# A hybrid decoder layer on eight cores: another order of the prefix, and all low parts of splits on VectorE

## The chip, the cores and the metric

One Trainium2 chip. The program runs on 8 cores, one instruction stream for all, each core with data of its own and no exchange between them. The time is that of the slowest core, in device microseconds (us); lower is better. PE is TensorE, ACT ScalarE, DVE VectorE, POOL GpSimd; SP is the queue that issues all DMAs here.

## The reference

One layer of a decoder on a prompt of 1024 tokens and 8 sampled sequences of 8 tokens, model width 1024, in float32:

```python
proj = u @ w_in                              # 1024 -> q 256, k 256, v 512, g 512, z 16, x_rg 512, g_rg 512
log_a = log_sigmoid(z_lr @ gla_w_gate + gla_b_gate) / 16
o, s_new = gla_chunked(q, k, v, log_a, s_gla)         # S_t = diag(a_t) S_{t-1} + k_t^T v_t ; o_t = q_t S_t
y_gla = rms_norm(o) * silu(g_gla)
xc, buf_new = causal_conv(x_rg, conv_buf, rg_conv_w, rg_conv_b)      # width 4, per channel
r, i = sigmoid(block(xc, w_a) + b_a), sigmoid(block(xc, w_x) + b_x)
a = exp(-8 * softplus(-lam) * r);  u = sqrt(1 - a*a) * (i * xc);  h_t = a_t*h_{t-1} + u_t
y_rg = hs * gelu(g_rg)
y = concatenate([y_gla, y_rg]) @ w_out
x = LN(alpha*x + y);  x = LN(alpha*x + (silu(x @ w_gate) * (x @ w_up)) @ w_down)
```

The states that the two recurrences leave are outputs as well.

## The kernel before

Each core owns 128 prompt tokens and one sampled sequence (W = 136 columns). To have the states in front of its own tokens it computes, in the prefix, the keys and the recurrent input for all T = 1032 columns of its stream (896 tokens before its own, padded with zeros where there are none). Everything lies with features on the 128 partitions and tokens along the free axis, in NCH = 3 chunks of 344 columns.

**Splits.** The prefix's matmuls run on float32r operands, so that each float32 operand is split in two: the high part is a copy rounded by ACT (hi, xh, xc_h, kdt_h), the low part is what a subtract leaves (lo, xl, xc_l, kdt_l). A product takes three matmuls: high x high, high x low, low x high (L508 to L510 for the projections, L555 to L557 for the gates, L586 to L588 for the state). High parts are made by ACT: tile_highs (L849) and gate_highs (L929). Low parts of x and of the keys' transposes are made by DVE, those of the weight tiles (tile_lows, L408) and of the gates' input (gate_lows, L439) by POOL.

**Units of the prefix.** A unit is one tile of 128 output columns of w_in times one chunk: 8 x 3 matmuls (`unit`, L487). Tile -1 is the gate's rank-16 input z, tiles 0 to 5 are two key tiles and four recurrent blocks: `KEY_TILES, XR_TILES = [0, 2], [1, 3, 4, 5]` (L77). Units 0 to 5 are z and tile 0, units 6 to 8 tile 1, and so on to unit 20. Unit u goes to PSUM bank u mod 4 and waits until ACT has read unit u - 4 (`read`, L851). Tiles 6 to 12 are tokens of x, for the state products. Raw tiles come by DMA into a ring of three slots (L327 to L338); a slot is asked for again when the last unit of its tile is done. Tiles 8 to 11 go into columns of x that are no longer wanted.

**Recurrent block c** (0 to 3): conv on DVE (rg_conv, four instructions, L1149 and L1152); high part on ACT, low part; three gate products on PE (`gates(c, j)`), each of 6 matmuls into banks 4 and 5, each waiting until ACT has made the tanh of the one before (rg_tanh, L919 and L920, semaphore gates_read); rg_decays on ACT (tanh and exp); rg_decay on DVE (five instructions, L1162 to L1172); rg_root on ACT (sqrt, with a table load of its own); rg_scan on DVE (L1177 to L1190).

**Keys.** z gives by the low-rank products (L539) the decays: cum on ACT, abs, exp and ln there (soft), then on DVE the minimum (L1196), two scans (L1199), be (L1201) and een (L1206); ACT makes the exponentials (L954 to L959), DVE multiplies (kd, L1213), PE transposes (turn_kd), ACT and DVE split (kdt_highs, L933; kdt_lows, L1218), and seven groups of 24 state products (state_products) follow, accumulated in four banks. The state itself (L648), the own tokens' projections (L659), attention, output projection, norms and feed-forward stand behind that, and the change touches none of them, but for the place of rg_root(3) in ACT's list.

**What sets the order.** Every engine's instructions are written out in a list by hand and run strictly in that order; engines meet only at semaphores. So what stands behind a waiting instruction on its engine waits too. The lists of SP start at L356, of POOL at L394, of PE at L594, of ACT at L867 and L947, of DVE at L1099 and L1192. The stream of the later weights (44 loads of 1 MB through 8 slots, `piece`, L340) starts when the last unit is done.

Of the kernel before, what the change touches and what calls it, by code (L numbers as in the profile page):

```python
# [23 lines left out]
F32 = mybir.dt.float32  # L24
# [5 lines left out]
P = 128  # L30
# [46 lines left out]
KEY_TILES, XR_TILES = [0, 2], [1, 3, 4, 5]  # L77
# [37 lines left out]
M_BANKS = [(len(UNITS) + i) % 4 for i in range(4)]  # L115

# [13 lines left out]
def build(nc, xt, xn, xo, zw_in, wt, stream, par_in, gw_in, wgate_in, mask_in, state_in,  # L130
          y_out, st_out_d, sp_out, ss_out):
    with ExitStack() as ctx:
# [6 lines left out]
        def size(shape):  # L139
            return -(-4 * int(np.prod(shape[1:])) // 32) * 32  # L140
# [7 lines left out]
        def new(name, shape, dt=F32):  # L148
            return at(name, shape, region(size(shape)), dt)
# [57 lines left out]
        cum = new("cum", [P, 2, T])  # L207
# [3 lines left out]
        R_SOFT = region(max(size([P, 2, T]), 2 * size([P, XW])))  # L211
# [11 lines left out]
        xc_h = [at(f"xc_h{c}", [P, XW], o, F32R) for c, o in enumerate((t2_at, t2_at + XB, R_SOFT, R_SOFT))]  # L223
        xc_l = [at(f"xc_l{c}", [P, XW], o, F32R) for c, o in enumerate((t1_at, t1_at + XB, R_SOFT + XB, R_SOFT + XB))]

# [96 lines left out]
        def _(sp):  # L322
# [69 lines left out]
        def _(pool):  # L392
# [12 lines left out]
            def tile_lows(n):  # L405
                b = tile_slot(n)
                pool.wait_ge(tile_high, n + 1)
                pool.tensor_tensor(lo[b][:, :, :], raw[b][:, :, :], hi[b][:, :, :].bitcast(F32),  # L408
                                   ALU.subtract).then_inc(tile_low, 1)

# [14 lines left out]
            tile_lows(1)  # L425
# [3 lines left out]
            tile_lows(2)  # L429
# [51 lines left out]
        def _(pe):  # L481
# [129 lines left out]
            turn_kd(4)
            turn_kd(5)
            unit(16)
            turn_kd(6)
            for j in range(NCH):
                unit(17 + j)
                gates(1, j)
            unit(20)
            gates(2, 0)
            for t in range(NT - 1):  # L620
                state_products(t, range(4))
                if t < 2:
# [215 lines left out]
        def _(act):  # L838
# [41 lines left out]
            read(1)  # L880
            for i in range(sum(X_CUTS[:2]), sum(X_CUTS)):
                x_highs(i)
# [3 lines left out]
            act.wait_ge(par_loaded, 16)  # L886
            step(act.activation(e0[:, :], pa(PA_LAM, 4), ACT.Abs))
            act.activation(e0[:, :], e0[:, :], ACT.Exp, scale=-1.0).then_inc(lam_ready, 1)
            for u in range(2, 6):
                read(u)  # L890
            tile_highs(2)
            read(6)
# [6 lines left out]
            act.wait_ge(lowrank_read, 2 * NCH)  # L899
            step(act.activation(soft[:, :, :], cum[:, :, :], ACT.Abs))  # L900
            read(7)
            act.activation(soft[:, :, :], soft[:, :, :], ACT.Exp, scale=-1.0).then_inc(exp_done, 1)
            read(8)
            act.wait_ge(exp_done, 1)
            act.activation(soft[:, :, :], soft[:, :, :], ACT.Ln, bias=1.0).then_inc(soft_ready, 1)
            act.wait_ge(gw_loaded, 16)
            act.activation(gw_h[:, :, :, :], gw[:, :, :, :], ACT.Copy).then_inc(gw_high, 1)
            tile_highs(3)

# [13 lines left out]
            def gate_highs(c):  # L923
                act.wait_ge(conv_ready, c + 1)
                if c == 2:
                    act.wait_ge(kd_turned, NT)
# [19 lines left out]

            read(9)  # L947
            gate_highs(0)
            read(10)
            tile_highs(4)  # L950

# [8 lines left out]
            read(11)  # L960
            act.wait_ge(proj_read, 12)
            act.activation(qk[:, 2:4, :], key[:, :, PRE:T], ACT.Copy).then_inc(exp_ready, 1)
            read(12)
            rg_tanh(0, 0)
            read(13)
            rg_tanh(0, 1)
            kdt_highs(0)
            kdt_highs(1)
            read(14)
            rg_tanh(0, 2)  # L970
            kdt_highs(2)
            kdt_highs(3)
            rg_decays(0)
            tile_highs(5)
            read(15)
            kdt_highs(4)
            kdt_highs(5)
            gate_highs(1)
            read(16)
            rg_root(0)  # L980
            kdt_highs(6)
            read(17)
            rg_tanh(1, 0)
            tile_highs(6)
            read(18)
            rg_tanh(1, 1)
            tile_highs(7)
            gate_highs(2)
            read(19)
            rg_tanh(1, 2)  # L990
            rg_decays(1)
            tile_highs(8)
            tile_highs(9)
            read(20)
            rg_tanh(2, 0)
            tile_highs(10)
            rg_tanh(2, 1)
            tile_highs(11)
            rg_root(1)
            rg_tanh(2, 2)  # L1000
            gate_highs(3)
            rg_decays(2)
            tile_highs(12)
            rg_tanh(3, 0)
            rg_tanh(3, 1)

            act.wait_ge(gates_done, 4 * NCH)
# [4 lines left out]
            rg_root(2)  # L1012
            rg_tanh(3, 2)
            rg_decays(3)
# [20 lines left out]
            for n in range(2):  # L1035
                own_reads(n)
            rg_root(3)
            for n in range(2, 7):
                own_reads(n)
# [50 lines left out]
        def _(dve):  # L1090
# [26 lines left out]
            for i in range(sum(X_CUTS[:2]), sum(X_CUTS)):  # L1117
                x_lows(i)
            split_z(1)

# [54 lines left out]
            def rg_scan(c):  # L1175
# [34 lines left out]
            dve.wait_ge(ex_ready, 1)  # L1210
            dve.wait_ge(proj_read, 12)
            for p in range(2):
                ins = dve.tensor_tensor(kd[:, p, :], key[:, p, 0:PRE], soft[:, p, 0:PRE], ALU.mult)  # L1213
            ins.then_inc(kd_ready, 1)

# [5 lines left out]
            for t in range(4):  # L1221
                kdt_lows(t)
            rg_conv(1)
            kdt_lows(4)
            kdt_lows(5)
            rg_decay(0)
            kdt_lows(6)
            rg_conv(2)
            rg_scan(0)
            rg_decay(1)  # L1230
            rg_conv(3)
            rg_scan(1)
            rg_decay(2)
            rg_scan(2)
            rg_decay(3)
# [249 lines left out]
```

## Time and profile before

| | us |
|---|---|
| three runs, median | 337.55 (337.44 to 339.78) |
| span of the profiled execution, slowest core | 336.6 (cores 334.4 to 336.6) |
| median of the runs less that span | 0.95 |
| PE busy | 305.9 (91%) |
| DVE busy | 161.7 (48%) |
| ACT busy | 125.9 (37%) |
| POOL busy | 68.5 (20%) |

The span runs from the first to the last instruction. Durations of single instructions come from that one execution. A "<-" behind an idle time names what ended it. Busy time of PE counts a matmul from its issue to its modelled end, so that neighbours overlap; the step from one start to the next is the better price.

### The profile page before, as it was taken

The page shows a single profiled execution, that of the slowest core. Times are in us where ns is not written, and L with a number is a line of the kernel's source. Part 1 is how long each engine was busy: PE and PEld are TensorE (multiplying, and loading weights), DVE is VectorE, ACT ScalarE, POOL GpSimd, SP SyncE. Part 2 cuts the span into 40 slices and gives each one's busy share as a digit, 9 for nine tenths or more (in the row PEclk, how much of TensorE's full clock was granted, in tenths as well). Part 3 has the DMA queues.
Part 4 walks back from the last instruction along what each step waited for, and adds up shares of the span by engine and source line. Part 5 has one row for each costly group of instructions (what it writes and reads, how often), then busy time and mean ns, then how long its engine had stood idle before and what let it go on. Part 6 is the DMA issues. An engine that isn't in the chain of part 4 may idle for free.

```text
span 336.6 us, 5469 instructions; the slowest of 8 cores (334.4 to 336.6 us)
## 1 busy us (share of the span) xinstructions
PE 305.9 (91%) x2344; PEld 299.7 (89%) x2344; DVE 161.7 (48%) x251; ACT 125.9 (37%) x220; POOL 68.5 (20%) x60
## 2 busy tenths in 40 slices
PE   7898898949979779699999999999999999999990
PEld 6797898949879779699899999999999999999990
DVE  1667149922999999959764367110001001000215
ACT  4655576074646574476327515100100002000103
POOL 3008009900518671600000122000000000010202
PEclk9999799969997959999999999999999999999998
DMA  6998010101023793495735676788888888870001
GB/s 149 292 302 244 3 63 12 53 1 62 0 70 119 241 289 157 134 298 196 248 127 181 239 278 231 256 301 272 267 302 298 257 285 293 296 261 25 2 0 66
DMA packets 12680, 60.33 MB, mean 179 GB/s; under 512 B 1664, under 2 KB 3952, under 8 KB 7024
## 3 DMA queue, kind: packets, MB, share of 16 engines
q1 hardware_dynamic: 12656, 59.99, 54.7%
q8 instruction: 18, 0.29, 0.4%
q14 instruction: 6, 0.05, 0.0%
HBM read 59.15 MB, written 0.84 MB: 178 GB/s over the span
## 4 chain that ended last, share of the span: by engine, by line
PE 54%; DVE 27%; ACT 7%; issue 4%; DMA 4%; SPq 3%; ACTq 0%; DVEq 0%
PE ps L783 23%; PE ps L826 12%; PE ps L659 5%; DVE xc L1152 5%; DMA raw<-wt 4%; PE ps L775 3%; SPq L325 3%; DVE cum L1199 3%; DVE hs L1186 2%; PE ps L509 1%; PE ps L508 1%; DVE t L1181 1%; DVE hs_own L1187 1%; DVE cum L1196 1%; PE ps L510 1%
## 5 line engine op out<-in xcount | busy, mean ns | idle before, releaser
L783 PE MATMUL ps<-x,slot 128*128 128x136 f32 x672 | 78.1, 279 | 0.4 <-ACT x L1073 0.4
L783 PEld LDWEIGHTS ps<-x,slot 128*128 128x128 f32 x672 | 77.9, 190 | 0.6 <-ACT x L1073 0.6
L508 PE MATMUL ps<-xh,hi 128*128 128x344 f32 x144 | 48.0, 333 | 1.7 <-POOL lo L408 1.7
L509 PE MATMUL ps<-xl,hi 128*128 128x344 f32 x144 | 47.3, 329 | 0.0
L510 PE MATMUL ps<-xh,lo 128*128 128x344 f32 x144 | 47.0, 327 | 0.0
L408 POOL TENSOR_TENSOR lo<-raw,hi 128x1024 fp32r<-128x1024 f32 x12 | 37.0, 3087 | 33.6 <-ACT hi L849 33.6
L826 PE MATMUL ps<-hid,slot 128*128 128x136 f32 x352 | 41.3, 279 | 0.0
L826 PEld LDWEIGHTS ps<-hid,slot 128*128 128x128 f32 x352 | 41.0, 190 | 0.0
L1389 DVE TENSOR_TENSOR hid<-sl,ps 128x136 f32<-128x136 f32 x21 | 6.2, 296 | 68.6 <-PE ps L783 68.2
L1085 ACT ACTIVATE sl<-ps 128x136 f32<-128x136 f32 x21 | 6.0, 284 | 67.4 <-PE ps L783 67.4
L508 PEld LDWEIGHTS ps<-xh,hi 128*128 128x128 f32 x144 | 28.4, 197 | 2.3 <-issue 1.3
L463 POOL TENSOR_TENSOR part_sum<-res 128x136 f32<-128x136 f32 x2 | 0.9, 470 | 134.7 <-DVE res L1321 134.7
L509 PEld LDWEIGHTS ps<-xl,hi 128*128 128x128 f32 x144 | 28.3, 197 | 0.0
L510 PEld LDWEIGHTS ps<-xh,lo 128*128 128x128 f32 x144 | 28.2, 196 | 0.0
L659 PE MATMUL ps<-x_own,slot 128*128 128x136 f32 x224 | 27.5, 281 | 0.6 <-ACT v L1020 0.6
L659 PEld LDWEIGHTS ps<-x_own,slot 128*128 128x128 f32 x224 | 26.5, 190 | 1.4 <-ACT v L1020 0.8
L1065 ACT ACTIVATE sqr<-cen 128x136 f32<-128x136 f32 (+1 forms) x12 | 4.0, 354 | 51.5 <-DVE cen L1332 51.4
L555 PE MATMUL ps<-xc_h,gw_h 128*128 128x346 f32 (+1 forms) x24 | 9.3, 387 | 13.0 <-ACT t L920 11.6
L1152 DVE SCALAR_TENSOR_TENSOR xc<-xr,par,xc 128x1036 f32<-128x1036 f32 x12 | 19.6, 1632 | 0.4
L555 PEld LDWEIGHTS ps<-xc_h,gw_h 128*128 128x128 f32 x24 | 5.1, 214 | 14.5 <-ACT t L920 12.5
L586 PE MATMUL ps<-kdt_h,hi 128*128 128x256 f32 x56 | 16.6, 296 | 0.0
L587 PE MATMUL ps<-kdt_l,hi 128*128 128x256 f32 x56 | 16.5, 295 | 0.0
(238 smaller groups left out, 493.6 us busy)
## 6 DMA issues: line engine op xcount, KB each, us to landing
slot<-stream SPq DMA_DIRECT2D x44, 1024.0 KB, 5.8
raw<-xn SPq DMA_DIRECT2D x7, 512.0 KB, 4.2
x_raw<-xt SPq DMA_DIRECT2D x8, 344.0 KB, 8.7
raw<-wt SPq DMA_DIRECT2D x5, 512.0 KB, 6.5
x_raw<-xt SPq DMA_DIRECT2D x8, 172.0 KB, 6.2
x_own<-xo SPq DMA_DIRECT2D x1, 544.0 KB, 17.2
y_out<-res SPq DMA_DIRECT2D x4, 136.0 KB, 1.8
mask<-mask_in SPq DMA_DIRECT2D x1, 518.0 KB, 15.2
```

Of the source, the lines that this page charges most:

```text
L325: sp.dma_start(x_raw[k][:, c, :], xt[k][:, c, :]).then_inc(x_loaded[i], 16)
L408: pool.tensor_tensor(lo[b][:, :, :], raw[b][:, :, :], hi[b][:, :, :].bitcast(F32), ALU.subtract).then_inc(tile_low, 1)
L508: pe.matmul(out, hi[b][:, c, :], xh[k][:, c, :], start=(c == 0), stop=False)
L509: pe.matmul(out, hi[b][:, c, :], xl[k][:, c, :], start=False, stop=False)
L510: return pe.matmul(out, lo[b][:, c, :], xh[k][:, c, :], start=False, stop=(c == KC - 1))
L555: pe.matmul(out, gw_h[:, c, m, :], xc_h[c][:, cols], start=True, stop=False)
L586: pe.matmul(out, hi[b][:, d, :], kdt_h[:, t, :], start=(t == 0 and q == 0), stop=False)
L587: pe.matmul(out, hi[b][:, d, :], kdt_l[:, t, :], start=False, stop=False)
L659: ins = pe.matmul(ps[n % 3][:, 0:W], weight(n * KC + c), x_own[:, c, :], start=(c == 0), stop=(c == KC - 1))
L783: return pe.matmul(ps[2 * m + f % 2][:, 0:W], weight(B_GU + (2 * f + m) * KC + c), x1[:, c, :], start=(c == 0), stop=(c == KC - 1))
L826: ins = pe.matmul(ps[4 + d % 2][:, 0:W], weight(B_DN + b), hid[:, f, :], start=(f == 0), stop=(f == NF - 1))
L1152: ins = dve.scalar_tensor_tensor(out=x[:, :], in0=xr[:, c, j:j + XW], scalar=cw[:, j, c:c + 1], in1=x[:, :], op0=ALU.mult, op1=ALU.add)
```

## The change

KEY_TILES become 3 and 4, XR_TILES 0, 1, 2 and 5. The DMA of par goes ahead of the second part of x, that of gw ahead of mask. All of tile_lows and gate_lows go from POOL's list to DVE's, in places chosen by hand. On PE the three gate products of block c are dealt out between the units of tile c + 2, those of block 3 behind state groups 2 to 4; the transposes of the keys stand between units 18 to 20, the last behind state group 2. A state group t waits for its own kdt_low rather than for all seven. ACT's and DVE's lists are reordered to match; xc_h and xc_l of blocks 2 and 3 lie over cum, no longer over soft. rg_root(3) stands ahead of all reads of own units. No instruction of the computation is left out or added.

```diff
-KEY_TILES, XR_TILES = [0, 2], [1, 3, 4, 5]
+KEY_TILES, XR_TILES = [3, 4], [0, 1, 2, 5]
+KEYS_READ = UNITS.index((KEY_TILES[-1], NCH - 1)) + 1
...
# SBUF
+        R_CUM = region(max(size([P, 2, T]), 2 * size([P, XW])))
+        cum = at("cum", [P, 2, T], R_CUM)
+        R_SOFT = region(size([P, 2, T]))
-        xc_h = [... (t2_at, t2_at + XB, R_SOFT, R_SOFT))]
+        xc_h = [... (t2_at, t2_at + XB, R_CUM, R_CUM))]
...
# SP
-            for i in range(2, len(X_PARTS)):
+            for i in range(2, X_CUTS[0]):
+                x_part(i)
+            sp.dma_start(par[:, :], par_in).then_inc(par_loaded, 16)
+            for i in range(X_CUTS[0], len(X_PARTS)):
                 x_part(i)
             tile(1)
-            sp.dma_start(par[:, :], par_in).then_inc(par_loaded, 16)
             sp.dma_start(wgate[:, :, :], wgate_in).then_inc(wgate_loaded, 16)
             tile(2)
+            sp.dma_start(gw[:, :, :, :], gw_in).then_inc(gw_loaded, 16)
             sp.dma_start(mask[:, :], mask_in.broadcast_to([P, XW])).then_inc(mask_loaded, 16)
-            sp.dma_start(gw[:, :, :, :], gw_in).then_inc(gw_loaded, 16)
...
# POOL: every tile_lows(n) and gate_lows(c) leaves its list; wgate_l and gw_l stay
# PE
-                if t == 0:
-                    pe.wait_ge(kdt_low, NT)
+                pe.wait_ge(kdt_low, t + 1)
...
+            unit(7)
+            unit(8)
+            for c in range(3):
+                for j in range(NCH):
+                    gates(c, j)
+                    unit(9 + NCH * c + j)
+            unit(18)
             turn_kd(0)
             turn_kd(1)
+            unit(19)
             turn_kd(2)
             turn_kd(3)
+            unit(20)
             turn_kd(4)
             turn_kd(5)
+            for t in range(NT):
                 state_products(t, range(4))
+                if 2 <= t < 2 + NCH:
+                    gates(3, t - 2)
+                if t == 2:
+                    turn_kd(NT - 1)
```

ACT's list after the change, from unit 2's read on (abs, exp and ln are the steps of soft; "exps" are L954 to L959; lam are L887 and L888, now behind read 1):

```
read 2, 3; tile_highs 2; read 4, 5, 6; cum x6; gw_h; gate_highs 0; abs; read 7; exp; read 8; ln;
tanh(0,0); read 9; tile_highs 3; tanh(0,1); read 10; gate_highs 1; tanh(0,2); decays 0; read 11; exps;
tanh(1,0); tile_highs 4; read 12; root 0; tanh(1,1); read 13; gate_highs 2; tanh(1,2); decays 1; read 14;
tile_highs 5; tanh(2,0); read 15; tanh(2,1); root 1; read 16; tanh(2,2); decays 2; read 17; qk;
tile_highs 6; read 18; kdt_highs 0, 1; tile_highs 7; read 19; kdt_highs 2, 3; tile_highs 8; read 20;
kdt_highs 4, 5; tile_highs 9; root 2; tile_highs 10; gate_highs 3; tile_highs 11; tanh(3,0); kdt_highs 6;
tile_highs 12; tanh(3,1); tanh(3,2); decays 3; mt x4; root 3; own_reads
```

gate_highs(2) waits for exp_ready 1 instead of kd_turned. DVE's list after the change, from the end of the x lows on:

```
tile_lows 1; split_z 1; lambda chain; split_z 2; conv 0; tile_lows 2; gate_lows 0; conv 1; cum minimum;
gate_lows 1; scans x2; be; een; tile_lows 3; decay 0; conv 2; tile_lows 4; gate_lows 2; scan 0; decay 1;
tile_lows 5; scan 1; kd; tile_lows 6; kdt_lows 0, 1; decay 2; kdt_lows 2, 3; tile_lows 7, 8; conv 3;
gate_lows 3; kdt_lows 4, 5; tile_lows 9, 10; kdt_lows 6; scan 2; tile_lows 11, 12; decay 3
```

Before, DVE's list from there was: split_z 1; lambda chain; split_z 2; conv 0; cum minimum; scans x2; be; een; kd; kdt_lows 0 to 3; conv 1; kdt_lows 4, 5; decay 0; kdt_lows 6; conv 2; scan 0; decay 1; conv 3; scan 1; decay 2; scan 2; decay 3.

## Rows read from the trace of the kernel before

**Rows 1.** The page's first line.

```profile
span 336.6 us, 5469 instructions; the slowest of 8 cores (334.4 to 336.6 us)
```

**Rows 2.** Three stretches: us, busy (x) of each engine, PEclk, DMA share, GB/s.

```profile
0.00:28.00 28.00, 24.33 (x142) 23.43 (x142) 13.46 (x21) 16.20 (x30) 5.38 (x22) 1.00 0.88 246
28.00:147.30 119.30, 101.54 (x629) 99.01 (x628) 93.15 (x88) 65.05 (x98) 51.89 (x21) 0.91 0.33 107
147.30:336.60 189.30, 180.00 (x1577) 177.30 (x1576) 55.04 (x143) 44.69 (x94) 11.19 (x18) 0.99 0.64 215
```

**Rows 3.** Who waited for whom, TensorE, 0 to 162 us: total, times, longest.

```profile
PE ps L555 <- ACT t L920: 11.6, 4, 4.4
```

**Rows 4.** Short stretches behind idle times, same columns.

```profile
8.00:12.00 4.00, 2.54 (x15) 2.21 (x15) 2.40 (x6) 2.78 (x6) 0.00 (x0) 1.00 0.98 273
36.00:40.00 4.00, 4.00 (x18) 3.99 (x17) 0.00 (x0) 3.97 (x7) 0.00 (x0) 0.57 0.00 0
...
101.00:105.00 4.00, 4.00 (x16) 4.00 (x17) 3.96 (x2) 3.11 (x5) 2.69 (x2) 0.57 0.64 249
```

**Rows 5.** TensorE in order of time: start, us, line, what [idle before <- releaser].

```profile
10.58 0.38 PE L502 MATMUL ps<-xh,zw 128*112 128x344 f32 x1 [1.46 <-DVE xl L1096]
...
28.79 0.40 PE L508 MATMUL ps<-xh,hi 128*128 128x344 f32 x1 [0.72 <-POOL lo L408]
...
32.49 0.32 PE L510 MATMUL ps<-xh,lo 128*128 128x344 f32 x1
...
35.02 0.40 PE L539 MATMUL ps<-z,wgate_h 112*128 112x344 f32 x1 [2.21 <-DVE z L1111]
...
100.94 0.43 PE L555 MATMUL ps<-xc_h,gw_h 128*128 128x346 f32 x1 [1.89 <-ACT t L920]
...
112.97 0.28 PE L586 MATMUL ps<-kdt_h,hi 128*128 128x256 f32 x1
...
115.69 0.28 PE L588 MATMUL ps<-kdt_h,lo 128*128 128x256 f32 x1
...
147.28 0.44 PE L648 MATMUL ps<-slot,mt 128*64 128x128 f32 x4
```

**Rows 6.** VectorE in order of time.

```profile
9.04 0.96 DVE L1105 TENSOR_TENSOR lo<-raw,hi 128x768 fp32r<-128x768 f32 x1 [1.02 <-ACT hi L876]
...
46.89 0.82 DVE L1149 TENSOR_SCALAR xc<-xr,par 128x1036 f32<-128x1036 f32 x1 [12.02 <-ACT xr L864]
...
47.75 3.96 DVE L1152 SCALAR_TENSOR_TENSOR xc<-xr,par,xc 128x1036 f32<-128x1036 f32 x3
...
56.18 8.74 DVE L1199 TENSOR_TENSOR_SCAN cum<-m,cum 128x1032 f32<-128x1032 f32 x2
...
64.95 2.19 DVE L1201 TENSOR_SCALAR be<-cum 128x2 f32<-128x2 f32 x1
...
143.06 1.23 DVE L1165 SCALAR_TENSOR_TENSOR tn<-tn 128x1036 f32<-128x1036 f32 x1
...
151.92 2.32 DVE L1186 TENSOR_TENSOR_SCAN hs<-t,t 128x1036 f32<-128x1036 f32 x1
```

**Rows 7.** GpSimd in order of time.

```profile
26.26 2.38 POOL L408 TENSOR_TENSOR lo<-raw,hi 128x1024 fp32r<-128x1024 f32 x1
...
62.71 4.41 POOL L408 TENSOR_TENSOR lo<-raw,hi 128x1024 fp32r<-128x1024 f32 x1
```

**Rows 8.** ScalarE in order of time.

```profile
25.11 1.06 ACT L849 ACTIVATE hi<-raw 128x1024 fp32r<-128x1024 f32 x1 [2.45 <-DMA raw<-wt]
...
27.05 0.45 ACT L859 ACTIVATE key<-ps 128x344 f32<-128x344 f32 x1
...
46.80 1.28 ACT L905 ACT_TABLE_LOAD   x1
...
48.09 1.93 ACT L905 ACTIVATE soft<-soft 128x2064 f32<-128x2064 f32 x1
...
67.17 1.98 ACT L954 ACTIVATE soft<-cum,be 128x896 f32<-128x896 f32 x2 [10.68 <-DVE be L1201]
```

More of the change, by code:

```diff
@@ L222, in build @@
         t1_at, t2_at = R_RG + 2 * XB, R_RG + 4 * XB
-        xc_h = [at(f"xc_h{c}", [P, XW], o, F32R) for c, o in enumerate((t2_at, t2_at + XB, R_SOFT, R_SOFT))]
-        xc_l = [at(f"xc_l{c}", [P, XW], o, F32R) for c, o in enumerate((t1_at, t1_at + XB, R_SOFT + XB, R_SOFT + XB))]
+        xc_h = [at(f"xc_h{c}", [P, XW], o, F32R) for c, o in enumerate((t2_at, t2_at + XB, R_CUM, R_CUM))]
+        xc_l = [at(f"xc_l{c}", [P, XW], o, F32R) for c, o in enumerate((t1_at, t1_at + XB, R_CUM + XB, R_CUM + XB))]
         att = Pack(R_SOFT, size([P, 2, T]))
@@ L880, in _ @@
             read(1)
+            act.wait_ge(par_loaded, 16)
+            step(act.activation(e0[:, :], pa(PA_LAM, 4), ACT.Abs))
+            act.activation(e0[:, :], e0[:, :], ACT.Exp, scale=-1.0).then_inc(lam_ready, 1)
             for i in range(sum(X_CUTS[:2]), sum(X_CUTS)):
@@ L885, in _ @@
             act.activation(wgate_h[:, :, :], wgate[:, :, :], ACT.Copy).then_inc(wgate_high, 1)
[L886 to L890, printed above, removed]
+            read(2)
+            read(3)
             tile_highs(2)
+            read(4)
+            read(5)
             read(6)
@@ L945, in rg_root @@
                 act.activation(tn[b][:, :], tn[b][:, :], ACT.Sqrt, scale=-1.0).then_inc(root_ready, 1)
+            act.wait_ge(gw_loaded, 16)
+            act.activation(gw_h[:, :, :, :], gw[:, :, :, :], ACT.Copy).then_inc(gw_high, 1)
+            gate_highs(0)
+            act.wait_ge(lowrank_read, 2 * NCH)
+            step(act.activation(soft[:, :, :], cum[:, :, :], ACT.Abs))
+            read(7)
+            act.activation(soft[:, :, :], soft[:, :, :], ACT.Exp, scale=-1.0).then_inc(exp_done, 1)
+            read(8)
+            act.wait_ge(exp_done, 1)
+            act.activation(soft[:, :, :], soft[:, :, :], ACT.Ln, bias=1.0).then_inc(soft_ready, 1)
+            rg_tanh(0, 0)
             read(9)
-            gate_highs(0)
+            tile_highs(3)
+            rg_tanh(0, 1)
             read(10)
-            tile_highs(4)
+            gate_highs(1)
+            rg_tanh(0, 2)
+            rg_decays(0)
+            read(11)
             act.wait_ge(be_ready, 1)
@@ L959, in _ @@
             act.activation(eb[:, :, :], cum[:, :, PRE:T], ACT.Exp, scale=1 / 16).then_inc(exp_ready, 1)
-            read(11)
-            act.wait_ge(proj_read, 12)
+            rg_tanh(1, 0)
+            tile_highs(4)
+            read(12)
+            rg_root(0)
+            rg_tanh(1, 1)
+            read(13)
+            gate_highs(2)
+            rg_tanh(1, 2)
+            rg_decays(1)
+            read(14)
+            tile_highs(5)
+            rg_tanh(2, 0)
+            read(15)
+            rg_tanh(2, 1)
@@ L962, in _ @@
+            rg_root(1)
+            read(16)
+            rg_tanh(2, 2)
+            rg_decays(2)
+            read(17)
+            act.wait_ge(proj_read, KEYS_READ)
             act.activation(qk[:, 2:4, :], key[:, :, PRE:T], ACT.Copy).then_inc(exp_ready, 1)
[L963 to L966, printed above, removed]
+            tile_highs(6)
+            read(18)
             kdt_highs(0)
             kdt_highs(1)
-            read(14)
-            rg_tanh(0, 2)
+            tile_highs(7)
@@ L988, in _ @@
[L988 to L1002, printed above, removed]
+            tile_highs(9)
+            rg_root(2)
+            tile_highs(10)
+            gate_highs(3)
+            tile_highs(11)
@@ L1033, in to_tokens @@
                 act.activation(vt[s][0:w, :], ps[5][0:w, :], ACT.Copy).then_inc(tok_ready, 1)
[L1035 to L1038, printed above, removed]
+            for n in range(7):
                 own_reads(n)
@@ L1118, in _, with tile_lows, gate_lows @@
                 x_lows(i)
+            def tile_lows(n):
+                b = tile_slot(n)
+                dve.wait_ge(tile_high, n + 1)
+                dve.tensor_tensor(lo[b][:, :, :], raw[b][:, :, :], hi[b][:, :, :].bitcast(F32), ALU.subtract
+                                  ).then_inc(tile_low, 1)
+            def gate_lows(c):
+                dve.wait_ge(xc_high, c + 1)
+                dve.tensor_tensor(xc_l[c][:, :], xc[c % 2][:, :], xc_h[c][:, :].bitcast(F32), ALU.subtract
+                                  ).then_inc(xc_low, 1)
+            tile_lows(1)
             split_z(1)
@@ L1219, in kdt_lows @@
                                   ).then_inc(kdt_low, 1)
-            for t in range(4):
-                kdt_lows(t)
-            rg_conv(1)
+            tile_lows(3)
+            rg_decay(0)
+            rg_conv(2)
+            tile_lows(4)
+            gate_lows(2)
+            rg_scan(0)
+            rg_decay(1)
+            tile_lows(5)
+            rg_scan(1)
+            dve.wait_ge(ex_ready, 1)
+            dve.wait_ge(proj_read, KEYS_READ)
+            for p in range(2):
+                ins = dve.tensor_tensor(kd[:, p, :], key[:, p, 0:PRE], soft[:, p, 0:PRE], ALU.mult)
+            ins.then_inc(kd_ready, 1)
+            tile_lows(6)
+            kdt_lows(0)
+            kdt_lows(1)
+            rg_decay(2)
+            kdt_lows(2)
+            kdt_lows(3)
+            tile_lows(7)
+            tile_lows(8)
+            rg_conv(3)
+            gate_lows(3)
             kdt_lows(4)
             kdt_lows(5)
-            rg_decay(0)
+            tile_lows(9)
+            tile_lows(10)
             kdt_lows(6)
[L1228 to L1233, printed above, removed]
             rg_scan(2)
+            tile_lows(11)
+            tile_lows(12)
             rg_decay(3)
```

94 lines of the change are left out of this document (13 added, 81 removed).

## The prediction

> **What bounds the kernel now.** I read the page's head first, then three long stretches, then the waits of TensorE (PE), then the four engines in order of time. The span is 336.6 us [rows 1], and PE is the busiest engine in each of three stretches, but not evenly so. From 147.3 on, the stretch that begins with the products of the state [rows 5], PE is busy 180.0 of 189.3 us at clock 0.99; between 28 and 147.3 it is busy 101.5 of 119.3 us and its mean clock is only 0.91 [rows 2]. So the tail is bound by matmuls that the change doesn't touch, and the middle has slack of two kinds. The idle kind: 119.3 - 101.5 = 17.8 us, of which 11.6 us are gate products waiting for the tanh that frees banks 4 and 5 [rows 3]. The slow kind: behind idle times of 2.21 and 1.89 us the granted clock of the next stretch is 0.57, a mix of the two levels 1.2 and 2.4 GHz, while behind 1.46 us it stayed at 1.00 [rows 4, 5]. At 0.91 over 119.3 us that is worth 0.09 x 119.3 = 10.7 us. Together about 28.5 us.
>
> I can check that sum from the work itself. A unit of 24 products takes 3.8 us at full clock (28.79 to 32.49 is 23 steps), a group of 24 state products 2.84 us (112.97 to 115.69 is 23 steps) [rows 5]. From 28 us on the prefix holds 15 units (57 us), 12 low-rank and 72 gate products at the same 0.16 us per product as in a unit (13.2 us), 14 transposes of 128 columns (1.2 us, from the time per column of the same rows, with two passes each) and 7 groups of state products (19.9 us): 91.3 us, and 28 + 91.3 = 119.3 against the 147.3 at which it ends. The missing 28 us are the same.
>
> Why the tanh is late is seen on VectorE (DVE) and GpSimd (POOL). The two scans of 1032 elements take 8.74 us there, a scan of 1036 elsewhere 2.32, and a two-element multiply 2.19; in the same stretch POOL's subtract takes 4.41 us, and 2.38 where DVE is nearly still [rows 6, 7]. Each collision costs DVE some 2.1 us. The chain conv, cum, scans, be ends in ScalarE (ACT) standing idle for 10.68 us in front of the key decays [rows 8], with the first tanh queued behind them.
>
> **The change, part by part.**
> Removed from POOL, added to DVE: 12 tile lows and 4 gate lows. A DVE subtract of 768 columns takes 0.96 us [rows 6], so 1024 or 1036 take 1.22 by the columns: 16 x 1.22 = 19.5 us more in DVE's queue. In return the collisions go. DVE's own list at clean prices from its first conv on: 4 convs of 0.82 + 3.96 = 4.8 (19.1); cum's minimum over 2064 elements 2.3 (twice an instruction of 1.23, less its start), two scans 4.65, be and een 0.7; the 15 lows still ahead 18.3; kd 2.1; 7 key lows 2.7; three scans of blocks 2.32 + 1.23 + small copies = 4.35 (13.1); four decays of four 1.23 and one of at most 0.82, less overlaps, 5.45 (21.8) [rows 6]. That is 85 us. From about 32.5 it would end at 117.5 if it never waited, so DVE becomes as long as PE's 91 us and every wait of DVE now counts.
>
> Moved: keys from tiles 0 and 2 to 3 and 4, so three recurrent blocks are ready early and gates of block c stand two tiles behind. par is issued ahead of the second part of x: 0.46 us more of SP's queue, no matter for x. It lets POOL's constants and the lambda chain start early. gw is issued ahead of mask; mask is wanted only by the first decay. The rest of the weights' DMA keeps its order: a ring tile is asked for when its predecessor's units end, and lands before I need it. New waits: xc_h of block 2 now lies over cum and waits for the exponentials on ACT's own queue ahead of it; in the walk below they end at 63.6 and it starts at 72.6, so nobody is delayed. If it did wait, key reads and the gates' low on DVE would stand behind it.
>
> Now the walk, in us of the same span. ACT's prices are a read 0.45 busy, of which the next instruction overlaps 0.1, a tile high 1.06, a table load 1.28, a pass over 2064 elements 1.93 [rows 8]; a tanh pair is 0.9, by its 2 x 346 elements between the read and the high.
> To 42: tile 1's high ends at 26.2 [rows 8], its low on DVE at 27.4 instead of POOL's 26.26 + 2.38 = 28.64 [rows 7]; unit 6 starts at 28.2 (28.79 now). The chain of small lambda instructions no longer meets POOL for long: last z split at 32.5, low-rank products at 32.6 instead of 35.02 [rows 5], and as PE then idled 0.2 and not 2.21 us, no slow clock (1.7 us saved). Units 7 and 8 end at 42.1.
> To 49: the first conv runs 32.5 to 37.3, gates' high to 38.4, both lows to 39.8. ACT does abs, exp, read, table load, log (1.9 each): 46.3, another table load 47.6, first tanh pair done 48.5. PE: gates(0,0) and unit 9 end at 46.8, so gates(0,1) waits 1.7 us. That lies between 1.46 (no slow clock) and 1.89 (slow clock) [rows 4, 5]; price 0 or about 2, I take 1.0.
> To 62: unit 10 ends at 53.2. ACT makes block 1's high only behind that read: 54.65. DVE has finished conv 1 (47.8) and cum's minimum (50.1) and stands in front of the block's low with both scans behind it: 4.5 us idle, low 55.9, scans 60.5, een 61.2, then the low of tile 3: 62.4. PE comes to unit 12 at 58.9 and waits 3.6 us. This is the new wait that takes the old one's place, and a slow clock stands behind it (2.8 us).
> To 92: from here DVE goes nearly without a pause: decay 0 to 67.9, conv 2 72.6, two lows 75.1, scan 0 79.4, decay 1 84.9, low 86.1, scan 1 90.5. PE with the slow clock: unit 12 69.0, 13 73.7, 14 78.7, 15 83.4, 16 88.1, 17 92.8, with only short waits (0.3 to 1 us) for the tanh behind a table load.
> To the end: read 17 at 93.7, kd 95.8, low 97, key lows 97.8, decay 2 103.2, key lows 103.9, tiles 7 and 8 106.4, conv 3 111.2, its high 112.3, its low 113.5. PE: 18 96.6, 19 100.7, 20 104.9, state groups 0 to 2 by 113.7, gates(3,0) at once, group 3 waits for tile 9's low (115.5), then groups and gates in turn: last product at 129.0. With the 1.0 from above: 130.0, against 147.28, so 17.3 us less.
> The tail takes 336.6 - 147.3 = 189.3; a wait of 0.6 us for ACT's read, which stands behind the square root of block 3, goes away because that block's decay is done near 132: 188.7. Span 318.7. The median of the runs stands 0.95 above this profile's span (337.55 - 336.6): 319.7 us, **forecast 320**.
>
> Bounds of what the trace doesn't show. The low of 1024 columns: below 0.96 it can't be, as that is 768 columns; above, POOL's 2.38 [rows 6, 7]. At 2.38 DVE's list grows by 16 x 1.16 = 18.6 us; at 0.96 it shrinks by 4. I take 1.22, near the DVE row. Slow clocks behind the two new waits: 0 to 2.8 each, so -3.8 to +1.8 around my sum. DVE and ACT handing work to each other at some 20 places, 0 to 0.15 us each beyond my ends: 0 to +3.
>
> POOL keeps one large subtract, gw_l, at 37 to 40, beside DVE's lows. Rows: be on two elements ended at 67.14 together with POOL's instruction, 62.71 + 4.41 [rows 6, 7]. The Trainium skill, SBUF (page "SBUF — State Buffer", section "SBUF: two separate sides"), says the shared port pair is an exclusive lock and the loser blocks for the whole instruction. By it DVE's two lows would end at 42.2 instead of 39.8, still before conv 1 can start (43.0), so the sum stays; without a lock it is the same. The page "TensorE: Matmul & The Clock Gate" of the Trainium skill, section on the engine queue depths, calls VectorE's queue strictly in order. That is what speaks against this change: by it the scans stand 4.5 us behind a low that waits for ACT; could they pass, tile 3's low would be there at 58 and the result some 5 us lower. My sum goes by order, as DVE's rows do.
>
> **Rivals.**
> A, PE is never held up: the 28.2 + 91.3 = 119.5 of the work itself, + 188.7 + 0.95 = 309. For it: DVE's 85 us fit. Against: ACT's log and table loads stand ahead of the first tanh whatever DVE does. Chance 0.10.
> B, the waits for tanh stay as frequent as now: four of 2.9 us in the mean (11.6 / 4 [rows 3]), each with some 2 us of slow clock. I have two such waits; two more at the gates of blocks 1 and 2, each behind a table load, add 2 x 4.9, less the 2.5 that later waits absorb: 327. For it: ACT now does root, table, tanh in that order in both blocks. Against: PE has a whole unit (3.8 us) to cover each. Chance 0.22.
> C, slower: DVE's single queue holds the low of each weight tile late. Place: the lows of tiles 3 to 8; price 3.6 idle + 2 slow clock for each, as I have for tile 3. Five more: 320 + 28 = 348. It decides from the fourth further late tile (17.3 / 5.6 = 3.1 pays the gain back). For it: DVE's list is 85 us in 85 us. Against: conv and decays that stand ahead of these lows are clean now, and each low has a unit or more of lead. Chance 0.03.
> D, the change doesn't do what it says: the lead is eaten by the weights' stream of the tail, which then sets the end, 337. Against: the stream's loads start when units end and so come earlier too, and the DMA share of the tail is 0.64 [rows 2]. Chance 0.03.
> The forecast itself, 316 to 324: 0.62.
>
> **How the numbers follow.** Likeliest 320. Low end: half way to A, 313; high end: B with its hand-overs, 328; outside lie most of A, C and D and a little of B, together under 0.2. Faster by over 1% (about what a measurement of this kernel tells from no change): forecast, A and B, 0.94; within 1%: D, 0.03; slower: C, 0.03.
>
> **What would show it.** Right: the first state product near 105 and the first product of the state near 130; L408's work on DVE at about 1.2 us each; no DVE scan or copy stretched by 2 us; a PE wait of 3 to 4 us at unit 12 for DVE's low, with DVE idle in front of the low of block 1; a tail of 188 to 190. Wrong: a low of 2 us or more on DVE; PE waits for lows at several tiles (C); more than two PE waits over 1.9 us with clock 0.5 behind them (B); none (A); PE waiting for weights in the tail, or a tail over 195 (D).

## The result, and the profile after

The changed kernel takes 323.27 us in the median of 4 runs (lowest 322.10), the kernel before 337.84 beside it; the ratio is 0.9527 (95% interval 0.9475 to 0.9578). Forecast were 320 us and a range of 313 to 328. In some executions of every program here, the kernel before too, the cores of one die or of both show a lower clock for a long part of the run (of the four above one, at 341.73 us); all ratios and all times of the experiments leave these out.

The page of the profile after: its first line, the engines' busy time, and the granted clock in 40 slices of 8 us.

```profile
span 321.0 us, 5476 instructions; the slowest of 8 cores (316.2 to 321.0 us)
PE 302.0 (94%) x2344; PEld 297.1 (93%) x2344; DVE 146.9 (46%) x267; ACT 127.3 (40%) x220; POOL 19.9 (6%) x44
PEclk9799999869999999999979999999999999999996
```

DVE has 16 large subtracts more and is busy 14.8 us less (161.7 before). The same three stretches as [rows 2], cut where the products of the state begin; columns as there:

```profile
0.00:28.00 28.00, 23.79 (x134) 23.09 (x135) 15.53 (x28) 16.94 (x30) 5.76 (x24) 0.94 0.88 266
28.00:130.80 102.80, 96.73 (x636) 95.10 (x635) 82.74 (x108) 72.39 (x104) 2.94 (x2) 0.97 0.32 107
130.80:321.00 190.20, 181.43 (x1577) 178.93 (x1576) 48.64 (x133) 37.98 (x86) 11.21 (x18) 0.97 0.64 220
```

The middle is 16.5 us shorter: PE's idle time in it fell from 17.8 to 6.1 us and its clock rose from 0.91 to 0.97. The tail, whose work is the same, is 0.9 us longer. PE's waits between 25 and 131 us (total, times, longest), against [rows 3]:

```profile
PE ps L486 <- DVE lo L1090: 3.4, 1, 3.4
PE ps L533 <- ACT t L879: 2.0, 2, 1.4
PE ps L563 <- DVE lo L1090: 0.7, 2, 0.4
```

So 11.6 us of waits for tanh became 2.0, and one wait for a DVE low is new. It stands in front of the first product of unit 12; the second row here is where the prefix ends ([rows 5] has 147.28):

```profile
63.10 0.63 PE L486 MATMUL ps<-xh,hi 128*128 128x344 f32 x1 [3.42 <-DVE lo L1090]
...
130.80 0.44 PE L616 MATMUL ps<-slot,mt 128*64 128x128 f32 x4
```

Why that low is late is read on DVE, then on ACT, in order of time:

```profile
48.16 2.30 DVE L1178 SCALAR_TENSOR_TENSOR cum<-cum,soft 128x2064 f32<-128x2064 f32 x1
55.55 1.24 DVE L1095 TENSOR_TENSOR xc_l<-xc,xc_h 128x1036 fp32r<-128x1036 f32 x1 [5.08 <-ACT xc_h L888]
56.70 4.50 DVE L1182 TENSOR_TENSOR_SCAN cum<-m,cum 128x1032 f32<-128x1032 f32 x2
61.23 0.17 DVE L1184 TENSOR_SCALAR be<-cum 128x2 f32<-128x2 f32 x1
...
61.73 1.22 DVE L1090 TENSOR_TENSOR lo<-raw,hi 128x1024 fp32r<-128x1024 f32 x1
```

```profile
54.02 0.46 ACT L830 ACTIVATE xr<-ps 128x344 f32<-128x344 f32 x1 [2.78 <-PE ps L488]
54.38 1.06 ACT L888 ACTIVATE xc_h<-xc 128x1036 fp32r<-128x1036 f32 x1
```

DVE stands 5.08 us in front of block 1's low, because ACT makes its high part behind read 10, and read 10 waits for unit 10. The reader also sees what the collisions had cost: the scans take 4.50 us where they took 8.74, be 0.17 where it took 2.19 [rows 6].

One POOL subtract (gw_l, L430) still meets DVE. POOL's row, then DVE's:

```profile
37.45 2.41 POOL L430 TENSOR_TENSOR gw_l<-gw,gw_h 128x1024 fp32r<-128x1024 f32 x1 [10.29 <-ACT gw_h L907]
```

```profile
38.36 2.60 DVE L1095 TENSOR_TENSOR xc_l<-xc,xc_h 128x1036 fp32r<-128x1036 f32 x1 [1.81 <-ACT xc_h L888]
```

DVE's low ends at 40.96, 1.10 us after POOL's end at 39.86: once POOL is done it needs about what it takes elsewhere (1.24). That is the exclusive lock of the Trainium skill, "SBUF — State Buffer", section "SBUF: two separate sides", and this row agrees with it. It costs nothing, as conv 1 behind it can't start before 43.43.

### The profile page after: what moved, and what is told of

Read it like the earlier page. It is cut to its first block, busy times and chain, and to the rows that moved or that the text cites. A ratio compares the mean times of both kernels' runs of the same rounds, so it can differ in the third digit from the quotient of the medians.

```text
span 321.0 us, 5476 instructions; the slowest of 8 cores (316.2 to 321.0 us)
## 1 busy us (share of the span) xinstructions
PE 302.0 (94%) x2344; PEld 297.1 (93%) x2344; DVE 146.9 (46%) x267; ACT 127.3 (40%) x220; POOL 19.9 (6%) x44
## 4 chain that ended last, share of the span: by engine, by line
PE 82%; DVE 8%; ACT 6%; DMA 2%; issue 1%; SPq 1%; ACTq 0%; DVEq 0%
PE ps L751 24%; PE ps L794 13%; PE ps L627 9%; PE ps L486 6%; PE ps L487 6%; PE ps L488 6%; PE ps L743 3%; DMA raw<-wt 2%; PE ps L563 2%; PE ps L564 1%; PE ps L565 1%; DVE cum L1182 1%; PE ps L480 1%; ACT L878 1%; PE ps L481 1%; PE ps L616 1%
## 5 line engine op out<-in xcount | busy, mean ns | idle before, releaser
L627 PE MATMUL ps<-x_own,slot 128*128 128x136 f32 x224 | 28.9, 291 | 0.0
L627 PEld LDWEIGHTS ps<-x_own,slot 128*128 128x128 f32 x224 | 28.1, 200 | 0.6 <-issue 0.5
L563 PE MATMUL ps<-kdt_h,hi 128*128 128x256 f32 x56 | 15.9, 284 | 0.7 <-DVE lo L1090 0.7
L1131 DVE SCALAR_TENSOR_TENSOR xc<-xr,par,xc 128x1036 f32<-128x1036 f32 x12 | 15.6, 1298 | 0.4
L564 PE MATMUL ps<-kdt_l,hi 128*128 128x256 f32 x56 | 15.7, 281 | 0.0
L565 PE MATMUL ps<-kdt_h,lo 128*128 128x256 f32 x56 | 15.7, 280 | 0.0
L743 PE MATMUL ps<-y,slot 128*128 128x136 f32 x128 | 15.2, 279 | 0.0
L743 PEld LDWEIGHTS ps<-y,slot 128*128 128x128 f32 x128 | 15.0, 190 | 0.0
L1090 DVE TENSOR_TENSOR lo<-raw,hi 128x1024 fp32r<-128x1024 f32 x12 | 14.4, 1218 | 0.9 <-ACT hi L817 0.9
## 6 DMA issues: line engine op xcount, KB each, us to landing
x_own<-xo SPq DMA_DIRECT2D x1, 544.0 KB, 14.6
```

The source lines that it names most:

```text
L627: ins = pe.matmul(ps[n % 3][:, 0:W], weight(n * KC + c), x_own[:, c, :], start=(c == 0), stop=(c == KC - 1))
L743: ins = pe.matmul(ps[WO_BANKS[d % 3]][:, 0:W], weight(B_WO + b), y[:, c, :], start=first, stop=last)
L1090: dve.tensor_tensor(lo[b][:, :, :], raw[b][:, :, :], hi[b][:, :, :].bitcast(F32), ALU.subtract).then_inc(tile_low, 1)
L1131: ins = dve.scalar_tensor_tensor(out=x[:, :], in0=xr[:, c, j:j + XW], scalar=cw[:, j, c:c + 1], in1=x[:, :], op0=ALU.mult, op1=ALU.add)
```

## The experiments

Theory: the time went to the collisions of DVE and POOL and to PE's waits with the slow clock behind them; what is left in the changed kernel is the wait at unit 12, caused by one position in ACT's list. Rivals: the order alone did it; the wait would only move; the slow clock doesn't hang on waits.

**The changed kernel again (e0, and later e9).** No edit.

> The changed kernel once more, so that the parts can be set beside it on one chip. Both theories: 323 us (322 to 324), ratio to the kernel before 0.957; prefix (first product of the state) near 131 us, one PE wait of 3.4 us for the low of tile 3, tail 189 to 190 us.

Measured: ratio 0.9507 (0.945 to 0.9564), 321.9 and 323.3 us. A second time, beside e10 below:

> The changed kernel, beside the one with block 1's high part early, on one chip: undisturbed runs 322 to 323.5 us, low-rank products to first product of the state 95 to 98 us.

Measured: 323.0 to 324.1 us, ratio 0.9553 (0.9521 to 0.9586). From the low-rank products (33.37 us) to the first product of the state (131.06) it was 97.7 us on the slowest core.

**Old order, lows on DVE (e1).** The lists of the kernel before, with only the subtracts moved:

```diff
 # POOL: tile_lows(1) to (12), gate_lows(0) to (3) removed
 # DVE
+tile_lows(1)
 split_z(1)
 ...
+tile_lows(2)
 rg_conv(0)
 cum minimum
+tile_lows(3); gate_lows(0)
 scans; be; een
+tile_lows(4)
 kd; kdt_lows 0 to 3; rg_conv(1); kdt_lows 4, 5
+tile_lows(5); gate_lows(1)
 rg_decay(0); kdt_lows(6); rg_conv(2)
+tile_lows(6); tile_lows(7); gate_lows(2)
 rg_scan(0); rg_decay(1)
+tile_lows(8); tile_lows(9)
 rg_conv(3)
+tile_lows(10); tile_lows(11)
 rg_scan(1)
+gate_lows(3)
 rg_decay(2)
+tile_lows(12)
 rg_scan(2); rg_decay(3)
```

> The kernel before in its own order of units, gates and ACT's list; only the tile and gate lows go from POOL to DVE. Theory one (the collisions of DVE and POOL are the larger part of what was lost): the cum chain shrinks from 20 to about 12 us (cum 2.3, low 1.2, low 1.2, scans 4.5, be 0.2, een 0.5), the first tanh pair comes near 66 instead of 71 us, no DVE copy is stretched by 2 us, and the prefix ends near 139 instead of 147: 329 us, ratio 0.975. Rival (the order of the work is what counts, the place of the lows matters little): 335 us or more, ratio 0.99 to 1.00. A third, that the 19.5 us of lows on DVE fall on the late decays and scans: PE waits for DVE lows at the state groups, 338 us.

Measured: 325.3 to 325.9 us, ratio 0.9595 (0.956 to 0.963). Theory one holds and was too small: this one edit brings 13.7 us (from 339.3 to 325.6 in the mean). DVE in order of time:

```profile
52.65 1.23 DVE L1096 TENSOR_TENSOR lo<-raw,hi 128x1024 fp32r<-128x1024 f32 x1
53.79 1.23 DVE L1101 TENSOR_TENSOR xc_l<-xc,xc_h 128x1036 fp32r<-128x1036 f32 x1
54.94 4.50 DVE L1188 TENSOR_TENSOR_SCAN cum<-m,cum 128x1032 f32<-128x1032 f32 x2
59.48 0.17 DVE L1190 TENSOR_SCALAR be<-cum 128x2 f32<-128x2 f32 x1
```

be is done at 59.7 instead of 67.1, with two more lows ahead of it. The third theory, lows in the way late in the prefix, is there too, but small: one wait, here PE's row, which the new order doesn't have.

```profile
121.36 0.65 PE L529 MATMUL ps<-xc_h,gw_h 128*128 128x346 f32 x1 [3.50 <-DVE xc_l L1101]
```

**New order, lows on POOL (e2).** The changed kernel with tile_lows and gate_lows taken out of DVE's list and put into POOL's:

```diff
 # POOL
+tile_lows(1)
 wgate_l
+tile_lows(2)
 causal; gw_l
+gate_lows(0); tile_lows(3); gate_lows(1); tile_lows(4); gate_lows(2)
+tile_lows(5) to tile_lows(10); gate_lows(3); tile_lows(11); tile_lows(12)
```

> The changed kernel with its new order, but the tile and gate lows back on POOL. Theory one: each of the 14 POOL subtracts beside a busy DVE costs DVE about 2.1 us, some 25 us against the 19.5 us of lows that DVE is rid of; DVE's list and POOL's 4.4 us each now stand in front of the state groups, the cum chain is stretched to 20 us again, and the prefix ends near 140: 332 us, ratio 0.983. Rival (order alone): 324 us, ratio 0.96.

Measured: 329.9 and 331.7 us, the kernel before beside it 338.7 to 340.3. Theory one's 332 is near, the rival's 324 is out; but the order without the move is worth 8.5 us. DVE's scans and be again:

```profile
55.29 6.59 DVE L1194 TENSOR_TENSOR_SCAN cum<-m,cum 128x1032 f32<-128x1032 f32 x2
61.91 2.20 DVE L1196 TENSOR_SCALAR be<-cum 128x2 f32<-128x2 f32 x1
```

POOL's subtract of 55.10 to 57.51 us met only the first of the two scans, and the next one met be; so the stretch to 20 us that I had expected didn't come (11.1 us from 52.95 to 64.1). PE's waits of this kernel:

```profile
PE ps L560 <- POOL xc_l L431: 5.2, 3, 3.4
PE ps L574 <- DVE kdt_l L1207: 3.2, 1, 3.2
PE ps L560 <- ACT t L906: 2.9, 3, 1.4
PE ps L544 <- DVE z L1105: 2.5, 1, 2.5
```

On this chip the lows alone bring 13.7 us, the order alone 8.5, both 16.7 (339.3 to 322.6): they overlap by 5.5 us. Each shortens the same waits at the gates: PE waits for tanh 11.6 us before, 3.0 in e1 and 2.9 in e2.

**Block 1's high part early (e3, again as e10).** On ACT:

```diff
-            read(10)
             gate_highs(1)
+            read(10)
             rg_tanh(0, 2)
```

> Changed kernel; on ACT the high part of block 1's gate input stands in front of read 10 instead of behind it. Theory (the 3.4 us wait at unit 12 comes from DVE's queue standing 5.1 us in front of that block's low, with both scans and tile 3's low behind it): the low starts at 52.3 instead of 55.6, tile 3's low ends near 59.8, the wait of PE shrinks from 3.4 to under 0.7 us, no slow clock follows on any core, span of the slowest core 3 to 6 us shorter: 318 us, ratio 0.942. Rival (PE would only wait for the tanh of block 1 behind the exponentials of the keys instead): the wait moves to gates(1,1), 2 us or more, and the time is within 1 us of 323.

> The one move that paid, once more beside the changed kernel: 316.3 to 319.1 us in undisturbed runs, 5 us (1.5%) under the changed kernel; low-rank products to first product of the state 91.6 us. Rival (the lead was the chip's, not the kernel's): within 1 us of the changed kernel.

Measured: e3 from 316.3 to 319.1 us, ratio 0.9336 (0.9247 to 0.9425); e10 from 316.1 to 318.1 us, ratio 0.9349 (0.9298 to 0.94), the changed kernel on the same chip 323.0 to 324.1 and 0.9553. The two intervals don't meet: 2% faster than the changed kernel, or 6.8 us in the mean, where 5 were expected. PE's waits in e3, core 2, 25 to 126 us, and DVE:

```profile
PE ps L533 <- ACT t L879: 2.0, 2, 1.4
PE ps L563 <- DVE lo L1090: 0.7, 2, 0.4
PE ps L486 <- DVE lo L1090: 0.2, 1, 0.2
```

```profile
53.33 1.24 DVE L1095 TENSOR_TENSOR xc_l<-xc,xc_h 128x1036 fp32r<-128x1036 f32 x1 [1.83 <-ACT xc_h L888]
54.49 4.50 DVE L1182 TENSOR_TENSOR_SCAN cum<-m,cum 128x1032 f32<-128x1032 f32 x2
...
59.52 1.22 DVE L1090 TENSOR_TENSOR lo<-raw,hi 128x1024 fp32r<-128x1024 f32 x1
```

The wait at unit 12 shrank from 3.4 to 0.2 us and DVE's wait from 5.08 to 1.83. From the low-rank products to the first product of the state core 2 takes 91.6 us (34.19 to 125.83) where the changed kernel takes 97.7 (33.14 to 130.80): 3.2 us of wait and 2.8 of slow clock. PE's rows at both ends, first of e3, then of the changed kernel:

```profile
34.19 0.32 PE L517 MATMUL ps<-z,wgate_h 112*128 112x344 f32 x1
...
125.83 0.33 PE L616 MATMUL ps<-slot,mt 128*64 128x128 f32 x2
```

```profile
33.14 0.32 PE L517 MATMUL ps<-z,wgate_h 112*128 112x344 f32 x1
```

All eight cores say the same: in e3 and e10 each takes 91.6 to 91.8 us at clock 1.00, in the changed kernel core 6, whose clock stays at 1.00, takes 94.9 and the others 96.4 to 97.7. The rival is out; the wait didn't move.

**Tile 3's low early (e4).** On DVE:

```diff
+            tile_lows(3)
             gate_lows(1)
             scans; be; een
-            tile_lows(3)
```

> Changed kernel; on DVE the low of tile 3 stands in front of the low of block 1 instead of behind the scans. DVE does it in its idle time near 50.5. Theory: the wait at unit 12 goes (3.4 to 0), unit 12 runs at 58.6 to 62.4, but the cum chain is no earlier, ACT's tanh of block 1 stands behind the exponentials until 65.2, and PE waits 2.5 to 3 us at gates(1,1): gain 1 us or less, 322 us, ratio 0.955. Rival (the wait at unit 12 is the whole loss): 318 us, ratio 0.942.

Measured: 319.9 to 320.3 us, ratio 0.9414 (0.9365 to 0.9463). Between the two: a wait did move to the tanh of block 1, as the theory had it, but at 1.80 us (on core 6, whose waits follow) and not 2.5 to 3, and the gain is about 3 us and not 1.

```profile
PE ps L533 <- ACT t L879: 3.2, 2, 1.8
PE ps L563 <- DVE lo L1090: 0.7, 2, 0.5
```

Most of the gain is clock. From the low-rank products to the first product of the state core 6 takes 94.0 us (33.49 to 127.51), 3.6 less than core 2 of the changed kernel. Cores that keep clock 1.00 take 93.8 here and 94.9 there: 1.1 us are shorter waits. The other 2.5 are slow clock: behind the wait of 1.80 us it costs 0.2 us, and on four of the eight cores only, behind the wait of 3.42 it cost up to 2.8. I had left out that decay 0 no longer has that low ahead of it; whether that made the wait shorter than 2.5 us was not tried.

**Both moves (e5, twice).** The edits of e3 and e4 together.

> Both moves together. Theory: the scans start at 53.5 behind both lows, be near 58, exponentials end at 61.2, first tanh of block 1 at 62.1, PE arrives at gates(1,1) at 62.4 and waits for nothing over 0.5 us between units 9 and 17: 317 us, ratio 0.938, 0 to 1 us better than the first move alone. Rival (DVE's list is the bound of the late prefix): as the first move alone or worse.

> The kernel with both moves again, beside the other two on one chip: 316.5 us (315.8 to 317.4).

Measured: 315.9 and 317.4 us the first time, ratio 0.9309 (0.9184 to 0.9434); 319.4 us the second time, where 315.8 to 317.4 was expected. The same stretch takes 91.6 to 91.7 us on all eight cores (32.28 to 123.92 on core 2), as in e3. The second move adds nothing to the first that these runs can show.

**Both moves and the first tanh ahead of the log (e8).** On ACT:

```diff
             read(8)
+            rg_tanh(0, 0)
             act.wait_ge(exp_done, 1)
             log of soft
-            rg_tanh(0, 0)
             read(9)
```

> The kernel with both moves, and on ACT the first tanh pair of block 0 in front of the log's table load instead of behind it and another load. Theory: the wait of 1.44 us at gates(0,1) goes, the log ends 1.0 to 1.5 us later (near 48), which DVE doesn't notice as its conv 1 ends at 48.2, so that prefix and span are 1 to 1.5 us shorter than with both moves: 315 us (fast runs 314.4 to 316). Rival (the cum chain is what bounds from there on): the log's end, and with it scans, exponentials and unit 15, move by 1 us, and nothing is gained.

Measured: 317.9 to 318.1 us, ratio 0.9363 (0.934 to 0.9385), where 315 was expected. The theory fell: the stretch is 91.0 to 91.1 us on all eight cores against 91.6, and the time lies between those that the kernel with both moves took. ACT in order of time:

```profile
45.25 0.55 ACT L878 ACTIVATE t<-ps,pk 128x346 f32<-128x346 f32 x1 [0.49 <-PE ps L535]
...
46.26 1.28 ACT L916 ACT_TABLE_LOAD   x1
47.55 1.93 ACT L916 ACTIVATE soft<-soft 128x2064 f32<-128x2064 f32 x1
...
50.79 1.28 ACT L878 ACT_TABLE_LOAD   x1
```

The first tanh needs no load and the wait of 1.44 us at gates(0,1) goes, but the load behind the log is now paid in front of tanh(0,1), block 1's high part comes at 52.97, and PE's waits for tanh only move to gates(1,0) and gates(1,2): 1.7 us in all, against 2.3 in e5, the 0.6 us that the stretch gained.

```profile
PE ps L533 <- ACT t L879: 1.7, 2, 1.0
PE ps L563 <- DVE lo L1090: 0.7, 2, 0.4
```

**The wait filled with work (e6, e7).** On PE, in the changed kernel; the products go to an unused bank and nothing of the computation changes:

```diff
                     gates(c, j)
+                    if (c, j) == (1, 0):
+                        for i in range(26):        # 14 in e7
+                            pe.matmul(ps[7][:, 0:P], ones_dv[:, :], ones_dv[:, :], start=True, stop=True)
                     unit(9 + NCH * c + j)
```

> Changed kernel; between gates(1,0) and unit 12 PE does 26 products of constants into an unused bank, about 3 us of work inside its 3.4 us wait. Nothing of the computation is changed. Theory (the idle time itself is harmless to DVE's chain, but a slow clock of 0 to 6 us follows it, different from core to core, and the slowest core sets the time): unit 12 starts at 63.1 as before and ends at 66.9 on every core instead of 66.9 to 69.7, span of the slowest core 1 to 2.5 us shorter: 321.5 us, ratio 0.952. Rival (the slow clock doesn't depend on this wait): same time within 0.5 us, and slow stretches behind 63 us stay.

Measured: 322.3 to 323.6 us, ratio 0.9498 (0.9459 to 0.9537). I had the price of the filling wrong: the 26 products took 5.7 us (60.74 to 66.46), 0.22 each, and unit 12 started 32.1 us behind the low-rank products instead of 30.0. It then ran at clock 1.00, so that loss and gain were about equal: the stretch is 97.0 to 97.1 us on all eight cores. Hence the shorter one:

> As the filled wait, but 14 products of constants between gates(1,0) and unit 12: each was seen to take 0.22 us (two passes of 0.11), so 3.1 us inside the wait of 3.4 us. Theory (idle time brings the slow clock, on some cores): unit 12 starts no later than before, takes 3.9 us on every core, and the slowest core gains 1 to 2.5 us: 321 to 322 us. Rival (the slow clock falls on some core anyway, at another place): the mean clock of the cores rises, but the slowest core's span stays within 0.5 us of the changed kernel's 321, 323 us.

Measured: 319.8 to 321.8 us, ratio 0.9445 (0.9382 to 0.9509). The wait left is 0.30 us, and the second and third product behind it start 0.16 us apart, which is full clock:

```profile
63.93 0.39 PE L486 MATMUL ps<-xh,hi 128*128 128x344 f32 x1 [0.30 <-DVE lo L1093]
64.17 0.32 PE L487 MATMUL ps<-xl,hi 128*128 128x344 f32 x1
64.33 0.32 PE L488 MATMUL ps<-xh,lo 128*128 128x344 f32 x1
```

On this core, core 1, the stretch is 94.9 us (34.00 to 128.88), and 94.9 to 95.0 on the others: 2.8 less than on the slowest core of the changed kernel, and just what its core 6 takes. So up to 2.8 us of the loss were clock alone. All three times lie under the changed kernel's lowest of 321.9, but on another chip. The interval of the ratio meets the one of e0 (0.945 to 0.9564) and not the one of e9 (0.9521 to 0.9586): a gain of 1 to 3 us in time is likely and not settled.

## Why the prediction came out as it did

The forecast, made as sums along one walk, was 320 for 323.27 measured, and its side and size hold: 17.6 us off forecast, 14.6 measured.

- **The walk held.** Low-rank products 33.1 (32.6 forecast), first tanh pair done 48.9 (48.5), wait at gates(0,1) 1.44 (1.7), be 61.4 (60.7), wait at unit 12 3.42 (3.6), with DVE 5.08 us idle in front of block 1's low (4.5), and no slow clock behind the 1.44, for which I had put in 1.0. The slow clock behind unit 12's wait cost 2.8 us on core 2 (2.8 forecast; none on core 6). The first state product came at 106.6 (105.2 plus that 1.0), the prefix ended at 130.8 (130.0). Luck has a part in that: without the 1.0 that didn't come the walk would have been 1.8 us short, not 0.8. e3 shows the cause, as it took the wait away by one line of ACT.
- **The lows' price held.** 1.22 was the estimate for 1024 columns; L1090 takes 1218 ns in the mean of 12.
- **The length of a wait alone doesn't decide on the slow clock.** I had read from [rows 4, 5] that 1.46 us brings none and 1.89 does. In the changed kernel core 2 fell to clock 0.50 from 12 to 14 us, behind waits of 1.59 us at 6.89 and 1.29 at 10.50, and core 6 kept 1.00 behind one of 1.61 at 10.54. The 3.42 us of unit 12 brought a slow clock on seven of eight cores, the 1.80 of e4 on four. That the low-rank products start 0.5 us later than forecast fits the early fall, as PE has no wait between it and them.
- **The tail was 1.5 us too short.** I gave it 188.7 us. It took 190.2 on the slowest core and on three others (0, 3, 7), but 188.5 or 188.6 on the other four; on core 6 it is 316.2 - 127.6 = 188.6. Between 160 and 166 us core 2 ran 41 products at clock 0.72, without any wait ahead of it; core 6 is 3.2 us further on in its work and ran 52 products at 1.00 from 157 to 163. What PE did just ahead were the small products of the sampled sequence (8x8, 128x16 and 8x128). The step that failed is the one that took slow clocks to come only behind waits, and the tail from core 2 alone. The trace of the kernel before had it on core 0: clock 0.72 from 174 to 180 us, behind the same small products and with no wait in front, and a tail of 191.2 us where the other seven cores took 189.4 to 189.6.
- **The time around the span was 1.3 us too small.** I added 0.95, the median of other runs less one profile's span. Where a run's own span is known, the difference is 1.7 to 1.8 for the kernel before and 1.8 to 2.2 for the changed one. The 0.95 mixed two executions; the step "the median stands 0.95 above this span" was no property of the kernel. The difference goes with the place of the lows: 1.7 to 1.8 in e2 (on POOL), 1.8 to 2.2 in e1 (on DVE). Why, no run shows; it takes back some 0.4 us of what the spans gain.
- 0.8 + 1.5 + 1.3 = 3.6 us, which is the whole of 323.27 - 319.7.
- **Rival B** (waits and clock stay frequent) was not it: two waits of 1.44 and 0.52 for tanh. **A** falls by the 3.42 us. **C**: e1 shows one late low of the 3.5 us kind, e2 a key low of 3.2 and a gate low of 3.4 us, the changed kernel one tile's low; never one per tile. **D**: PE waits for no weights in the tail, which is under 195 us.
- What the prediction called in-order blocking of DVE as speaking against the change is shown by e3: with nothing moved on DVE, the high part one place earlier on ACT gives back 6.0 us of prefix. The DVE rows of the changed kernel agree with the strict order that the Trainium skill, "TensorE: Matmul & The Clock Gate" (the paragraph on engine queue depths), gives for VectorE's queue: cum's scans had their input at 50.5 and ran at 56.70, behind the low.

What stays open: what starts the slow clock near 160 us, on four of the eight cores and without a wait, and why the time around the span grew.

## What to carry to other kernels

When two engines stretch each other's instructions, add up the stretches before the work: 19.5 us more work on DVE left it with less busy time, and moving the subtracts alone brought 14 of the 17 us. When an order is written by hand, look for each engine's longest idle time in front of an instruction whose input another engine could have made earlier; here that was one line, worth 6 to 7 us, and filling a wait was worth less than removing it. Add the time around the span from the same execution as the span, and take the price of a stretch from all cores and not from one: the slowest core of the next execution may be another.

## What was not expected of the hardware

The same wait has different consequences on different cores of one execution. The wait at unit 12 is 3.4 us on all eight; the rows below are the windows of core 2, then of core 6, behind it (columns as in [rows 2]), and with 160 to 166 us.

```profile
58.00:64.00 6.00, 2.58 (x14) 2.32 (x13) 5.96 (x7) 3.86 (x8) 0.00 (x0) 0.86 0.22 87
64.00:70.00 6.00, 6.00 (x25) 6.00 (x24) 5.86 (x7) 2.31 (x6) 0.00 (x0) 0.57 0.01 3
...
160.00:166.00 6.00, 6.00 (x41) 5.80 (x42) 2.93 (x7) 2.97 (x5) 0.00 (x0) 0.72 0.51 178
```

```profile
58.00:64.00 6.00, 2.59 (x17) 2.33 (x17) 5.93 (x8) 3.86 (x9) 0.00 (x0) 1.00 0.26 90
64.00:70.00 6.00, 6.00 (x40) 6.00 (x40) 5.89 (x6) 5.02 (x7) 0.00 (x0) 1.00 0.00 0
...
160.00:166.00 6.00, 6.00 (x51) 5.84 (x50) 0.10 (x1) 5.00 (x9) 0.00 (x0) 1.00 0.49 180
```

Core 2 ran 25 products at clock 0.57, most of them at 1.2 GHz, where core 6 ran 40 at 2.4 GHz. (From 160 to 166 us core 6 is 3.2 us further on in its work.) As the slowest of eight cores sets the time, the kernel pays for a slow clock that most cores see only in part: behind this wait it lasted some 7 us on cores 0, 2 and 3, some 4 on 1, 4, 5 and 7, and core 6 had none; over the eight cores the spans run from 316.2 us at a mean clock of 0.991 to 321.0 at 0.969.
